# The last gate columns in two groups of 256, and the last two weight splits at fixed places between the gate steps

**Profiler page.** One profiled execution on the slowest core, in us unless ns is written; L12 is line 12 of the kernel. 1 busy time (PEld: TensorE's weight loads), 2 busy tenths in 40 slices (PEclk: granted clock), 3 DMA queues, 4 the chain that ended last, 5 costly groups with the idle time before them and its releaser, 6 DMA issues.

```text
span 845.5 us, 10142 instructions; the slowest of 8 cores (837.5 to 845.5 us)
## 1 busy us (share of the span) xinstructions
PE 816.2 (97%) x3852; PEld 667.7 (79%) x3852; DVE 516.4 (61%) x718; ACT 414.6 (49%) x590; POOL 48.9 (6%) x54
## 2 busy tenths in 40 slices
PE   7999999999997999999999999999999999999993
PEld 6788888888886888887788888888898888766761
DVE  4944452255668356774665755667787436768795
ACT  5744452344446244444545544547543343647764
POOL 0100000000000000001010110000334010000000
PEclk9999999999999999999999999999999999999997
DMA  8863243223138233553563554465653476589991
GB/s 246 259 201 124 100 136 114 75 75 99 51 100 272 77 100 101 198 167 133 158 194 125 166 179 149 127 223 190 214 194 128 146 264 201 185 265 318 329 335 50
DMA packets 39488, 143.08 MB, mean 169 GB/s; under 512 B 4560, under 2 KB 4560, under 8 KB 39056
## 3 DMA queue, kind: packets, MB, share of 16 engines
q1 hardware_dynamic: 37152, 133.19, 48.6%
q0 software_dynamic: 2144, 9.21, 3.3%
q10 hardware_dynamic: 144, 0.03, 0.1%
HBM read 141.36 MB, written 1.05 MB: 168 GB/s over the span
## 4 chain that ended last, share of the span: by engine, by line
PE 78%; DVE 7%; ACT 6%; DMA 5%; issue 3%; SPq 0%; ACTq 0%; DVEq 0%
PE acc L674 15%; PE acc L676 14%; PE acc L675 14%; PE own L674 8%; PE own L676 8%; PE own L675 8%; ACT w_hi L1025 2%; DVE w_lo L1302 2%; DMA raw<-in_slabs 2%; DMA raw<-in_x_feat 2%; DMA arena<-in_slabs 2%; PE tr L909 1%; PE tr L803 1%; PE st L818 1%; PE misc L790 1%
## 5 line engine op out<-in xcount | busy, mean ns | idle before, releaser
L1302 DVE TENSOR_TENSOR w_lo<-raw,w_hi 128x1024 fp32r<-128x1024 f32 x132 | 161.8, 1233 | 121.3 <-ACT w_hi L1025 120.2
L674 PE MATMUL acc<-u_hi,w_lo 128*128 128x512 f32 x472 | 185.8, 394 | 5.5 <-ACT w_hi L1025 3.1
L676 PE MATMUL acc<-u_hi,w_hi 128*128 128x512 f32 x472 | 184.5, 391 | 0.0
L675 PE MATMUL acc<-u_lo,w_hi 128*128 128x512 f32 x472 | 184.3, 391 | 0.0
L1025 ACT CAST w_hi<-raw 128x1024 fp32r<-128x1024 f32 x132 | 137.2, 1045 | 73.3 <-PE own L676 35.0
L674 PEld LDWEIGHTS acc<-u_hi,w_lo 128*128 128x128 f32 x472 | 88.9, 188 | 26.4 <-issue 5.0
L676 PEld LDWEIGHTS acc<-u_hi,w_hi 128*128 128x128 f32 x472 | 89.0, 189 | 18.8
L675 PEld LDWEIGHTS acc<-u_lo,w_hi 128*128 128x128 f32 x472 | 89.1, 189 | 18.2
L1302 DVE TENSOR_TENSOR w_lo<-arena,w_hi 128x1024 fp32r<-128x1024 f32 x59 | 72.9, 1238 | 23.1 <-ACT w_hi L1025 22.8
L674 PE MATMUL own<-w_hi,u_lo 128*128 128x512 f32 (+1 forms) x224 | 86.5, 386 | 0.0
L676 PE MATMUL own<-w_hi,u_hi 128*128 128x512 f32 (+1 forms) x224 | 83.1, 371 | 0.0
(11 more groups left out here) (279 smaller groups left out, 1230.3 us busy)
## 6 DMA issues: line engine op xcount, KB each, us to landing
raw<-in_slabs SPq DMA_DIRECT2D x147, 512.0 KB, 4.4
arena<-in_slabs SPq DMA_DIRECT2D x72, 512.0 KB, 5.4
raw<-in_x_feat SPq DMA_DIRECT2D x11, 512.0 KB, 5.9
arena<-in_x_tok POOLq DMA_DIRECT2D x8, 512.0 KB, 6.0
arena<-in_x_moment SPq DMA_DIRECT2D x8, 512.0 KB, 4.6
raw<-in_x_moment SPq DMA_DIRECT2D x8, 512.0 KB, 4.3
arena<-in_x_feat SPq DMA_DIRECT2D x4, 512.0 KB, 9.6
arena<-in_rows POOLq DMA_DIRECT2D x2, 1024.0 KB, 10.0
```

The lines of the kernel that those rows point to most:

```text
L674: mm(ps, s_lo, m_hi, start=start, stop=False)
L675: mm(ps, s_hi, m_lo, start=False, stop=False)
L676: return mm(ps, s_hi, m_hi, start=False, stop=stop)
L1302: v.tensor_tensor(lo, raw_for(w), hi.bitcast(F32), ALU.subtract).then_inc(lo_done, 1)
```

**Starting point.**

| what | value |
| --- | --- |
| time, median of 2 runs | 848.94 us (847.83 to 850.06) |
| profiled execution, its own time | 847.33 us |
| its span, slowest core | 845.5 us (the 8 cores: 837.5 to 845.5) |
| granted TensorE clock, mean by core | 0.989 to 0.994 |
| busy share: PE / DVE / ACT | 97% / 61% / 49% |
| DMA over the span | 168 GB/s read; 8 or 9 tenths busy in the slices just before the last |
| cast of a piece, ScalarE, 128 x 1024 | 1,045 ns mean |
| activation, ScalarE, 128 x 512 | 633 ns mean |
| subtraction of a piece, VectorE, 128 x 1024 | 1,233 ns mean |
| elementwise on VectorE, 128 x 512 / 128 x 256 | 0.68 / 0.42 us |
| last matmul to the end of the span | 831.8 to 845.5 us |

**Computes.**

```
h = h + y                                   # y: output projection of the mixer
e = rms_norm(p @ ple_proj, ple_norm_w)
gate = sigmoid(rms_norm(h, ple_gate_norm_w) @ ple_gate_w + ple_gate_b)
h = h + gate * e
out = rms_norm(h, final_norm_w)             # (1, 1024, 2048) float32
```

**Modification.** The fourth group's products go into two banks of 256 columns each (`co[3]` and the free bank `own_ps[0]`): its first four pieces hold all 16 row tiles of the first 256 columns, the last four those of the second. So there are five column groups in the gate steps, the last two of 256 columns. The steps of group 2 and of the first half, and the last two splits, are put at fixed places ahead of the first product of the last eight pieces. In the final part the sum of the first four partial sums is formed ahead, the Newton step is one operation shorter, VectorE scales three of the four column groups and ScalarE the fourth, which it also stores through its own queue.

```
+    def ahead():
+        split.append(split[-1] + 1)
+        order.append(("split", split[-1]))
...
+                if g == NGRP - 1 and at % 8 == 0:
+                    order += [("finS", 2), ("finW", 1), ("finB", 2)]
+                    ahead()
+                    order += [("finE", 2), ("finC", 2), ("finZ", 3)]
+                    ahead()
+                    order += [("finQ", 2), ("finS", 3), ("finB", 3), ("finW", 2), ("finE", 3), ("finC", 3), ("finQ", 3), ("finW", 3)]
                 piece(("T", kq, g, j))
                 order += steps.get(at, [])
-                if g:
-                    order += [[], [("finS", g - 1)], [], [("finB", g - 1)], [("finE", g - 1)], [],
-                              [("finC", g - 1)], [("finQ", g - 1)]][at % 8]
-                if g > 1 and at % 8 == 2:
-                    order.append(("finW", g - 2))
+                if 0 < g < NGRP - 1:
+                    order += {1: [("finS", g - 1)], 3: [("finB", g - 1)], 4: [("finE", g - 1)], 6: [("finC", g - 1)],
+                              7: [("finQ", g - 1)]}.get(at % 8, [])
+                    if g > 1 and at % 8 == 2:
+                        order.append(("finW", g - 2))
                 at += 1
-        order.append(("finZ", g))
-    order += [("finS", NGRP - 1), ("finW", NGRP - 2)] + [(step, NGRP - 1) for step in ("finB", "finE", "finC", "finQ")]
-    order += [("end",)]
+        order.append(("finZ", g if g < NGRP - 1 else NGRP))
+    order += [("fsum",), ("finS", NGRP), ("finB", NGRP), ("finE", NGRP), ("finC", NGRP), ("finQ", NGRP), ("end",)]
...
+            def last_group(w, q, j):
+
+                ps = fin_bank(NGRP - 1 + q // 2)
+                for n, k in enumerate(last_rows(q, j)):
+                    if w in WHOLE:
+                        r = whole_row(k)
+                        ins = mm(ps, h_whole[:, r * P:r * P + P], raw_at(RAW_NO["w", w])[:, n * 256:n * 256 + 256],
+                                 start=False, stop=k == KT - 1)
+                    else:
+                        ins = passes(ps, u_hi[:, k, H_COLS], u_lo[:, k, H_COLS], *weights(w, n * 256, n * 256 + 256), k == 0, False)
+                return ins
...
-                    act.wait_ge(t_w, NGRP)
-                    for g in (1, 3):
-                        cols = slice(g * G, (g + 1) * G)
-                        A(h_tok[:, cols], h_tok[:, cols], ACT.Copy, scale=r_f).then_inc(out_ready[1], 1)
+                    act.wait_ge(t_w, 2)
+                    cols = slice(G, 2 * G)
+                    A(h_tok[:, cols], h_tok[:, cols], ACT.Copy, scale=r_f).then_inc(out_scaled, 1)
+                    act.wait_ge(out_scaled, 1)
+                    nc.scalar.dma_start(out[:, cols], h_tok[:, cols]).then_inc(out_stored, 16)
...
+                elif kind == "fsum":
+                    vec_e.wait_ge(f_four, 1)
+                    chain(v.reduce_sum(n_sum, f_ss[:, 0:NGRP], axis=mybir.AxisListType.X))
+                    chain(v.tensor_scalar(f_part, n_sum, 1.0 / D, EPS, ALU.mult, ALU.add))
...
                 elif kind == "end":
+                    times_final(NGRP)
                     vec_e.wait_ge(t_sq, 1)
-                    mean_square(f_ss)
-                    times_final(NGRP - 1)
-                    row_factor(3, r_f).then_inc(rf_ready, 1)
+                    v.tensor_scalar(n_var, f_ss[:, NGRP:NGRP + 1], 1.0 / D, f_part, ALU.mult, ALU.add).then_inc(nvar_ready, 1)
+                    vec_e.wait_ge(nvar_ready, 3)
+                    vec_e.wait_ge(ny_ready, 3)
+                    chain(v.scalar_tensor_tensor(out=n_tmp, in0=r_f, scalar=n_var, in1=r_f, op0=ALU.mult, op1=ALU.mult))
+                    chain(v.tensor_scalar(n_tmp, n_tmp, -0.5, 1.5, ALU.mult, ALU.add))
+                    v.tensor_tensor(r_f, r_f, n_tmp, ALU.mult).then_inc(rf_ready, 1)
                     vec_e.wait_ge(rf_ready, 1)
-                    vec_e.wait_ge(t_w, NGRP)
-                    for g in (0, 2):
+                    vec_e.wait_ge(t_w, NGRP + 1)
+                    for g in (0, 2, 3):
                         cols = slice(g * G, (g + 1) * G)
-                        v.tensor_scalar(h_tok[:, cols], h_tok[:, cols], r_f, None, ALU.mult).then_inc(out_ready[0], 1)
+                        v.tensor_scalar(h_tok[:, cols], h_tok[:, cols], r_f, None, ALU.mult).then_inc(out_ready, 1)
```

More of the change, by code:

```diff
@@ L77, with fin_piece, fin_cols, last_rows @@
 KSPLITS = ((KT // 2 - 1, 0), (1,), (2,), (3,), (4,), (5,), (6,), ())
+def fin_piece(c):
+    return ("T", 3, c, 1) if c < NGRP - 1 else ("T", 1 if c == NGRP - 1 else 3, NGRP - 1, 1)
+def fin_cols(c):
+    return slice(c * G, (c + 1) * G) if c < NGRP - 1 else slice((NGRP - 1) * G + (c - NGRP + 1) * G // 2, (NGRP - 1) * G + (c - NGRP + 2) * G // 2)
+def last_rows(q, j):
+    return [4 * kq + 2 * j + kk for kq in (q % 2, q % 2 + 2) for kk in range(2)]
 def schedule():
     order, pieces = [], []
+    def ahead():
+        split.append(split[-1] + 1)
+        order.append(("split", split[-1]))
     def piece(entry):
@@ L358, in build @@
         o_ss, o_var, o_r, o_tmp = (small[:, 16 + 12 * q:28 + 12 * q] for q in range(4))
-        h_ss, e_ss, f_ss = small[:, 64:68], small[:, 68:72], small[:, 72:76]
+        h_ss, e_ss, f_ss, f_part = small[:, 64:68], small[:, 68:72], small[:, 102:107], small[:, 107:108]
         r_h, r_e, r_f = small[:, 76:77], small[:, 77:78], small[:, 78:79]
@@ L456, in build @@
         rf_ready, t_w = sem("rf_ready"), sem("t_w")
-        t_z, t_sp, t_ls, t_sig, t_h, t_sq = (sem(n) for n in ("t_z", "t_sp", "t_ls", "t_sig", "t_h", "t_sq"))
-        out_ready, out_stored = [sem("out_ready0"), sem("out_ready1")], sem("out_stored")
+        t_z, t_sp, t_ls, t_sig, t_h, t_sq, f_four = (sem(n) for n in ("t_z", "t_sp", "t_ls", "t_sig", "t_h", "t_sq", "f_four"))
+        out_ready, out_scaled, out_stored = sem("out_ready"), sem("out_scaled"), sem("out_stored")
         act_steps, vec_steps, pool_steps = sem("act_steps"), sem("vec_steps"), sem("pool_steps")
@@ L574, in whole_pair, with fin_part, fin_bank @@
             return rows_of[:, q // 2 * 2 * P:q // 2 * 2 * P + 2 * P].rearrange("p (a n) -> p a n", n=P)
+        def fin_part(bufs, c):
+            return bufs[c % 2] if c < NGRP - 1 else bufs[c % 2][:, 0:G // 2]
+        def fin_bank(c):
+            return co[c][:, :] if c < NGRP - 1 else (co[NGRP - 1] if c == NGRP - 1 else own_ps[0])[:, 0:G // 2]
         def product_done(eng, entry):
@@ L609, in _ @@
                 sp.dma_start(raw_at(q), src).then_inc(raw_loaded[RAW_SLOT[q]], 16)
-            for g in range(NGRP):
-                sp.wait_ge(out_ready[g % 2], g // 2 + 1)
+            for n, g in enumerate((0, 2, 3)):
+                sp.wait_ge(out_ready, n + 1)
                 sp.dma_start(out[:, g * G:(g + 1) * G], h_tok[:, g * G:(g + 1) * G]).then_inc(out_stored, 16)
@@ L986, in _ @@
                     wait_piece(w)
-                    for kk in range(2):
+                    for kk in range(2 if g < NGRP - 1 else 0):
                         k = 4 * kq + 2 * j + kk
@@ L993, in _ @@
                                           k == 0, False)
+                    if g == NGRP - 1:
+                        if kq == 2 and j == 0:
+                            pe.wait_ge(e_copied, NGRP)
+                        last = last_group(w, kq, j)
                     last.then_inc(piece_done, 1)
@@ L1224, in _ @@
                 elif kind == "finS":
-                    g = e[1]
-                    act.wait_ge(t_z, g + 1)
-                    softplus(g_l[g % 2], g_t[g % 2]).then_inc(t_sp, 1)
+                    c = e[1]
+                    lt, gt = fin_part(g_l, c), fin_part(g_t, c)
+                    act.wait_ge(t_z, c + 1)
+                    softplus(lt, gt).then_inc(t_sp, 1)
                 elif kind == "finE":
-                    g = e[1]
-                    act.wait_ge(t_ls, g + 1)
-                    A(g_l[g % 2], g_l[g % 2], ACT.Exp).then_inc(t_sig, 1)
+                    c = e[1]
+                    lt = fin_part(g_l, c)
+                    act.wait_ge(t_ls, c + 1)
+                    A(lt, lt, ACT.Exp).then_inc(t_sig, 1)
                 elif kind == "finQ":
-                    g = e[1]
-                    act.wait_ge(t_h, g + 1)
+                    c = e[1]
+                    act.wait_ge(t_h, c + 1)
                     st.wait()
-                    ins = A(junk, g_t[g % 2], ACT.Square, accum_out=f_ss[:, g:g + 1])
-                    if g == NGRP - 1:
+                    gt = fin_part(g_t, c)
+                    ins = A(junk[:, 0:gt.shape[1]], gt, ACT.Square, accum_out=f_ss[:, c:c + 1])
+                    if c == NGRP:
                         ins.then_inc(t_sq, 1)
+                    elif c == NGRP - 1:
+                        ins.then_inc(f_four, 1)
+                        act.wait_ge(f_four, 1)
                     else:
@@ L1281, in times_final @@
                 vec_e.wait_ge(t_h, g + 1)
```

(30 more changed lines are left out.)

**Effect.** The edit hardly moved the run time (+0.39%).

The changed kernel is slower: its time over the time before is 1.0039, with a 95% interval of 1.0024 to 1.0054. On the 848.94 us of before that is 3.3 us, or 852.3 us. It lies inside the forecast range, on the forecast side of the time before, and is twice the 1.6 us that were forecast.

A forecast was written before the change was run, and what follows sets the result against it. In-order ScalarE and VectorE, handing work to each other, were taken to bind the slowest core. Last matmul 4.8 us later, less 3.0 in the tail, is 1.8 us longer; predicted 850.5 us, range 846.3 to 853.0.

The forecast's parts named there:

- VectorE and ScalarE, not TensorE or the weight stream, set the pace here: On the slowest core, ScalarE and VectorE, taking weight splits and gate steps strictly in order, bind; they run late.
- the first moved split: Last group: the next-to-last weight split, now behind third-group gate steps, ends at 830.2; TensorE needed it at 827.10, 3.1 us lost.
- the second moved split: Last group: the last weight split's subtraction, behind two additions and a gate step, ends at 833.3; TensorE waits about 1.6 us more.
- the last product then comes about 11.5 us after the third group's first step: End of the products: the last matmul ends near 836.6 instead of 831.8, 4.8 us later, narrow products included.
- the tail shortens by 3.0 us: Serial tail of 13.7 us after the last matmul: 3.0 us come off, 2.2 and about 0.8 us.
- narrower steps: Tail: nine elementwise steps on half the columns save about 0.25 us each, 2.2 us together.
- the early sum, the shorter Newton step and the stores: Tail: three of four partial sums added early, one Newton step fewer, three SyncE stores instead of four: about 0.8 us saved.
- narrow products cost 0.7 us: TensorE, fourth group: 256-column products, 72 for 36 and 16 for 8 at full precision, add about 0.7 us.
- a core less late with its splits: Rival: on the last-ending core both splits are in time, only 0.7 paid against 3.0, 846.6 us; no separate chance given.
- the order of the splits: Last group: the last two splits behind third-group gate steps are the larger cost, TensorE waits of 3.1 and about 1.6 us.
- the forecast's sum: Whole kernel: last matmul 4.8 us later with narrow products included, less 3.0 us in the tail, is 1.8 us longer.

**Why the prediction was right in direction and half the size.**

The main cause of the measured outcome: VectorE and ScalarE, which were already late, got more to do between the third group's first gate step and the last group's first step, and both chains that end in that last step became longer by it. Before the change that stretch took 6.8 us, with it 12.6 on the mean of the cores, and the shorter tail gave back only 1.8.

- One chain is TensorE's. The last two weight splits stand behind gate steps of the third group, so the last products come late. With this order alone put into the kernel before, without narrow products and without gate steps on a fifth group, the stretch also took 12.6 us on the mean, the last step waited 4.3 to 6.3 us for its product, and the kernel took 1.0084 of the time before. In the change, too, the product comes last, by 0.8 us on the cores at full clock and by over 3 us on three others.
- The other chain is that of VectorE and ScalarE themselves. They have the gate steps of 256 more columns and the third group's final-weight step in the stretch, and hand the steps to each other. With the two splits put back ahead of the gate steps, TensorE waited for neither on seven of eight cores, and on core 0 the last product had ended 3.67 us before VectorE came to read it. The stretch still took 10.5 us, and the kernel 1.0020 of the time before. Cutting in this kernel the third group's gate steps to 64 of 512 columns, products unchanged, shortened the stretch by 2.0 us and brought the time to 0.9991.

Each of the two alone keeps the stretch long, so mending one frees it only down to the other: 1.7 of the 3.3 us remained with the splits put back. The intervals of these two ratios overlap; the traces tell the kernels apart, 10.5 us on seven of eight cores against 11.4 to 13.9 on six.

- That VectorE and ScalarE, not TensorE or the weight stream, set the pace here. Right, by the runs just told, though in the change they do it by way of TensorE: its late products are late because of the splits that these engines owe it. The Trainium skill, page "PSUM — Partial Sum Buffer", section "Engine vs sequencer instructions", calls the queues of these engines strictly first in, first out. The traces agree: the subtraction that TensorE needs began 0.67 us after the third group's first step before the change and 3.70 us after it with the change (828.18 against 824.48), because of what stood ahead of it.
- That the first moved split costs TensorE 3.1 us. Right: 3.01 to 3.14 us on six cores, and 3.2 us with the order alone changed.
- That the second moved split costs about 1.6 us more. Too much: 1.20 us on the two cores at full clock; less where the clock had fallen, since slower products arrive at it later.
- That the last product then comes about 11.5 us after the third group's first step (825.06 to 836.6). Right at full clock: the step that reads it began 11.36 and 11.38 us after it on cores 5 and 1. What was missing is the fall of the granted clock to 0.50 behind the wait, a term of 2.2 to 2.5 us on three of six cores and 0.4 on a fourth. With 29 useless products in the waits the clock stayed at 1.00 and the stretch was 11.4 us on all eight cores. This is one of the two steps that failed: on the mean of the six cores it is 1.2 us of the time between the two first steps. The timed ratio fell by no more than 0.0007 when the waits were filled, within the noise, so what the clock adds to the time of the whole program is not resolved.
- That the tail shortens by 3.0 us, 2.2 by narrower steps and 0.8 by the early sum, the shorter Newton step and the stores. This is the other step that failed, and it is of the same size: 13.7 us became 11.3 to 12.7, 1.8 less on the mean. The narrower steps gave 2.0 us on core 4, nearly as forecast. The early sum and the shorter Newton step gave 0.2 (1.63 us became 1.43), and the time from the scaling to the end, with the stores, was as long as before on core 4, 0.2 us shorter on core 5 and up to 1.2 us longer elsewhere.
- That narrow products cost 0.7 us. Off in size: 256-column products start 0.12 us apart, and the four pieces of the first half take 6.03 us between second products (819.04 to 825.07 on core 4 after) against 5.92 before (819.68 to 825.60), so 0.1 us. At full precision eight narrow products took 1.89 us and four wide ones 1.88. In the second half the waits hide what is left.
- The forecast named a rival: a core less late with its splits would pay only 0.7 us and the kernel would take 846.6 us. Its condition never arose. In the kernel before, the third group's first gate step came 4.8 to 6.2 us after its last product had ended on all eight cores, on the core that ended at 837.5 us as on the one that ended at 845.5; cores that end early are not less late with this step. After the change all six cores showed the 3.0 us wait.
- The forecast blamed the order of the splits for nearly all of the loss and gave the chain of the added gate steps no time of its own. The order is enough for the longer stretch, but undoing it would not have undone the loss: 1.7 of the 3.3 us remained. In the trace before, a sign of it could be read: the last group's first step had waited just 0.41 us for its product, so both chains ended together and there was no room on VectorE for more steps ahead of it.
- The sum. At full clock, with the waits filled, the traces show +4.6 us in the stretch and -2.0 in the tail, +2.6 against the +1.8 of the forecast's sum; 1.6 is what its final figure of 850.5 says. The fall of the clock brings this to +4.0 in the traces, and +3.3 was timed.

**What to carry to other kernels.**

Work that is moved ahead of a last product is free only if the engines that do it have room there; look at how long the step that reads the last product had waited for it (0.41 us here), and take that as the room there is, not the engine's busy share over the whole span (61% here). A weight split belongs ahead of elementwise steps in an in-order list when the product that needs it is near, since what stands ahead of it delays TensorE: here the subtraction moved from 0.67 to 3.70 us behind the gate step, and TensorE waited 3.0 us. When two chains end at the same step, look at both before mending one: here either alone kept the stretch over 10 us. And price an idle gap of TensorE of three microseconds as possibly more than its length: here up to another 2.5 us went to a lower clock on some cores.

**What was not expected of the hardware.**

The same idle gap of 3.0 us led to the half clock until into the last eight products on three of six cores, for part of it on one, and to no fall on two, within a single execution. What tells the cores apart was not tried.

Two queues for the stores did not make them faster. The kernel before issued four stores on one queue; the kernel after issues three there and one on ScalarE's. The issue rows give size and the median time from issue to landing, first before, core 4:

```profile
out<-arena SPq DMA_DIRECT2D x4, 256.0 KB, 3.1
```

then after, core 4, and after, core 6:

```profile
out<-arena SPq DMA_DIRECT2D x3, 256.0 KB, 3.7
out<-arena ACTq DMA_DIRECT2D x1, 256.0 KB, 3.2
```

```profile
out<-arena SPq DMA_DIRECT2D x3, 256.0 KB, 4.9
out<-arena ACTq DMA_DIRECT2D x1, 256.0 KB, 3.4
```

The four stores are issued closer together, within 1.4 us instead of 1.8, and those on SyncE's queue land later. The tail before was 13.65 to 13.77 us on all cores; with two queues it spread from 11.31 to 12.66. That the second queue is the reason is not shown, and one run speaks against it: with the order of the splits alone changed and all four stores on one queue, six cores had a tail of 13.7 us and stores that landed in 3.1 to 3.2 us, and two cores had tails of 14.9 and 15.3 us and stores that landed in 3.6 and 4.6 us. Late landing is there without a second queue.
